# Experts in fours on 32-column quarters, each group gathering its own rows, with an indexed second pass for one expert

## The edit

Experts go in fours: each runs on a 32-column quarter of the array and takes at most 32 of its own rows. There is no sorted copy of all tokens: for each group of four TensorE gathers 128 columns, 32 for each expert, straight into the operand of gate and up, and does so for the next group while the present one is between its two matmul stages. One expert with 33 to 64 rows may exist: its number is computed, read into a register by the transfer queue, its three matrices are loaded a second time by that index, and a pass of its own (one quarter) handles its rows from 33 on. If two experts hold more than 32 rows, or one more than 64, a branch runs eight passes for every group of four. There are seven homes for experts instead of six; which one is loaded when, and what it waits for, is listed in order. The last group's matrices come in halves.

```diff
-WIN = 64
-WINDOWS = PAIRS // WIN
-TEAMS = EXPERTS // 2
-COLS = PAIRS + WIN
+WIN = 32
+WINDOWS = L // WIN
+QUADS = EXPERTS // 4
+OVER = QUADS
+ROUNDS = [0, OVER] + list(range(1, QUADS))
+ROUND_OF = {q: r for r, q in enumerate(ROUNDS)}
...
-HOMES = SLOTS + 2
+HOMES = SLOTS + 3
+FIRST_LOADS = HOMES - 1
+SEQUENCE = list(range(FIRST_LOADS)) + ["over"] + list(range(FIRST_LOADS, EXPERTS))
+HOME = {e: i % HOMES for i, e in enumerate(SEQUENCE)}
+BEFORE = {e: SEQUENCE[i - HOMES] for i, e in enumerate(SEQUENCE) if i >= HOMES}
...
-        xsT = cut(0, KT, COLS)
-
-        xw = cut(4608, 2 * KT, WIN).rearrange("p (u k) n -> p u k n", u=2)
+        home_5, home_6 = cut(0, 3, 2048), cut(6144, 3, 2048)
         mix_down = mixT[:].rearrange("p k t -> p (k t)").rearrange("p (k n) -> p k n", n=D)
-        far_down = cut(5632, 2, D)
-        tok_gate_up = tok[:].rearrange("p g (k n) -> p g k n", n=FE)
-        far_gate_up = cut(11264, 2, KT // 2, FE)
-        y_sb = rstd[:].rearrange("p a t -> p (a t)")
-        act_g = cut(7680, FE)
-        act_e = cut(7936, FE)
-        put = cut(8192, 2 * BLK, 2, WIN).rearrange("p (u b) h r -> p u b h r", u=2)
-        put_two = cut(14240, BLK, 2, WIN)
-        own_rows = sb("own_rows", [P, WINDOWS, TEAMS])[:]
-        turned = cut(10240, 2, 512)
-
-
-        put_both = cut(8192, 2 * BLK, 3, WIN).rearrange("p (u b) h r -> p u b h r", u=2)
-        act_turned = cut(10240, 2, FE)
-        put_turned = ((cut(10752, L), cut(11008, L)), (cut(8960, L), cut(13312, L)))
-        y_low = (cut(9216, 512), rstd[:].rearrange("p a t -> p (a t)"))
-        y_high = (cut(9728, 512), cut(14752, 512))
-        rank = sb("rank", [P, BLK, EXPERTS + 2])[:]
-        w_all = sb("w_all", [P, BLK, EXPERTS + 2])[:]
-        pick = cut(9216, BLK, PAIRS)
-        col_no = cut(13600, PAIRS)
-        strict = cut(14112, P)
-        tmp_cols = cut(14240, PAIRS)
+        xw = cut(12288, KT, P)
+        act_g = cut(13312, FE)
+        act_e = cut(13864, FE)
+        pick = cut(14120, BLK, 4, WIN)
+        put = cut(14376, BLK, 4, WIN)
...
             sp.wait_ge(tile_ready, IN_UNITS[4])
             load_gate_up(2)
             load_down(2)
+            sp.wait_ge(pv_done, 8)
+            load_gate_up(5)
+            load_down(5)
             sp.wait_ge(mo_done, 4)
             load_gate_up(1)
             load_down(1)
-            load_down(5)
-            load_quarter(5, 0, 1)
-            load_quarter(5, 1, 1)
             sp.wait_ge(mo_done, KT)
             load_gate_up(3)
             load_down(3)
...
             load_half(4, 0)
-            sp.wait_ge(gather_done, 1)
-            load_quarter(5, 0, 0)
-            sp.wait_ge(gather_done, 1 + KT)
-            load_quarter(5, 1, 0)
-            for team in range(HOMES // 2, TEAMS):
-                sp.wait_ge(gate_up_used, team - HOMES // 2 + 1)
-                if team == TEAMS - 1:
-                    for k_half in range(2):
-                        load_last_halves(k_half)
-                else:
-                    for e in (2 * team, 2 * team + 1):
+            sp.wait_ge(flags_ready, 2)
+            crowd = sp.value_load(over_i[0:1, 0:1], min_val=0, max_val=EXPERTS - 1)
+            for g, src in enumerate((gate_d, up_d)):
+                sp.dma_start(expert_half("over", g).unsqueeze(1), src[:, bass.ds(crowd, 1), :]
+                             ).then_inc(arrived[HOME["over"]], 16)
+            sp.dma_start(expert_down("over").unsqueeze(1), down_d[:, bass.ds(crowd, 1), :, :]
+                         ).then_inc(down_there[HOME["over"]], 16)
+            for q in range(1, QUADS):
+                later = [e for e in range(4 * q, 4 * q + 4) if e >= FIRST_LOADS]
+                if q < QUADS - 1:
+                    for e in later:
+                        sp.wait_ge(gate_up_used, round_of(BEFORE[e]) + 1)
                         load_gate_up(e)
-                sp.wait_ge(chunk_used, 2 * (team - HOMES // 2) + 2)
-                for e in (2 * team, 2 * team + 1):
-                    load_down(e)
+                        sp.wait_ge(chunk_used, round_of(BEFORE[e]) + 1)
+                        load_down(e)
+                    continue
+                sp.wait_ge(gate_up_used, max(round_of(BEFORE[e]) for e in later) + 1)
+                for half in range(2):
+                    k = slice(half * D, (half + 1) * D)
+                    for e in later:
+                        for g, src in enumerate((gate_d, up_d)):
+                            sp.dma_start(expert_half(e, g)[:, k], src[:, e, k]
+                                         ).then_inc(last_gate_up if half else arrived[HOME[e]], 16)
+                sp.wait_ge(chunk_used, max(round_of(BEFORE[e]) for e in later) + 1)
+                for half in range(2):
+                    d = slice(half * 512, (half + 1) * 512)
+                    for e in later:
+                        sp.dma_start(expert_down(e)[:, :, d], down_d[:, e, :, d]
+                                     ).then_inc(last_down if half else down_there[HOME[e]], 16)
...
+            def gather_tiles(q, tiles):
+
+                for j in tiles:
+                    for b in range(BLK):
+                        rhs = pick_over[:, b, :] if q == OVER else pick[:, b].rearrange("p e r -> p (e r)")
+                        at = (j % 4) * P
+                        last = pe.matmul(ps[:, 2 + j // 4, at:at + rhs.shape[1]], lhsT=tok[:, b, j * P:(j + 1) * P],
+                                         rhs=rhs, start=b == 0, stop=b == BLK - 1)
+                return last
...
+            def gate_up_tiles(q, tiles):
+
+                for k in tiles:
+                    for g, e in enumerate(experts_of(q)):
+                        at = slice(WIN * g, WIN * (g + 1))
+                        last = pe.matmul(ps[at, 0, :].rearrange("p (g n) -> p g n", g=2), lhsT=xw[:, k, at],
+                                         rhs=expert_gate_up(e, k), start=k == 0, stop=k == KT - 1, skip_group_check=True)
+                return last
...
+            def down_half(q, half):
+
                 for k in range(2):
+                    for g, e in enumerate(experts_of(q)):
+                        at = slice(WIN * g, WIN * (g + 1))
+                        last = pe.matmul(ps[at, 2 + half, :], lhsT=act_turned[:, k, at],
+                                         rhs=expert_down(e)[:, k, half * 512:(half + 1) * 512], start=k == 0, stop=k == 1,
+                                         skip_group_check=True)
                 return last
 
+            def combine(q, tiles):
+
+                for t in tiles:
+                    y = y_high if t // 4 else y_low
+                    last = pe.matmul(ps[:, 4 + t // 2, (t % 2) * L:(t % 2 + 1) * L],
+                                     lhsT=y[rows_of(q), (t % 4) * P:(t % 4 + 1) * P], rhs=put_turned[rows_of(q)],
+                                     start=False, stop=False, skip_group_check=True)
...
+            def gather(r):
+
+                pe.wait_ge(picked, r + 1)
                 for half in range(2):
+                    gather_tiles(ROUNDS[r], range(4 * half, 4 * half + 4)).then_inc(gathered, 1)
+
+            def expert_round(r):
+
+                q, late = ROUNDS[r], r == len(ROUNDS) - 1
+                gate_up_there(q)
+                pe.wait_ge(xw_ready, 2 * r + 1)
+                gate_up_tiles(q, range(4))
+                pe.wait_ge(xw_ready, 2 * r + 2)
+                if late:
+                    pe.wait_ge(last_gate_up, 128)
+                gate_up_tiles(q, range(4, KT)).then_inc(gate_up_used, 1)
+                pe.wait_ge(put_ready, r + 1)
+                turn_puts(q).then_inc(puts_turned, 1)
+                if not late:
+                    gather(r + 1)
+                pe.wait_ge(act_ready, r + 1)
+                pe.wait_ge(puts_taken, r + 1)
+                turn_acts(q).then_inc(acts_turned, 1)
+                down_weights_there(q)
+                pe.wait_ge(acts_taken, r + 1)
+                if not late:
+                    pe.wait_ge(xw_ready, 2 * r + 4)
+                down_half(q, 0).then_inc(low_done, 1)
+                if late:
+                    pe.wait_ge(low_taken, r + 1)
+                    for t in (0, 2):
+                        combine(q, (t, t + 1)).then_inc(comb_done, 1)
+                    pe.wait_ge(last_down, 64)
+                down_half(q, 1).then_inc(chunk_used, 1)
+                if not late:
+                    pe.wait_ge(low_taken, r + 1)
+                    combine(q, range(4))
+                pe.wait_ge(high_taken, r + 1)
+                if not late:
+                    combine(q, range(4, KT))
                 else:
+                    for t in (4, 6):
+                        combine(q, (t, t + 1)).then_inc(comb_done, 1)
...
-            pe.wait_ge(windows_ready, 2)
-            pe.wait_ge(pad_ready, 5)
+            pe.wait_ge(htr_taken_a, 4)
+            gather(0)
+            pe.wait_ge(flags_ready, 2)
```

(146 more changed lines are left out.)

473 lines of the change are left out of this document (155 added, 318 removed).

## What the kernel has to compute

```python
def hierarchical_moe(h, w_group, b_group, w_router, b_router, w_gate, w_up, w_down):
    t = h.reshape(-1, d)                                   # 256 tokens x 1024
    g_sel = jnp.argmax(t @ w_group + b_group, axis=-1)     # one of 4 groups
    ...
    top_v, top_i = lax.top_k(e_logits, TOPK_EXPERT)        # 2 of the 8 experts of the group
    w_top = jax.nn.softmax(top_v, axis=-1) * p_group[:, None]
    eid = g_sel[:, None] * EXPERTS_PER_GROUP + top_i
    comb = jnp.sum(jax.nn.one_hot(eid, N_EXPERTS) * w_top[..., None], axis=1)
    hg = jnp.einsum('nd,edf->nef', t, w_gate)              # 32 experts, 1024 x 256
    hu = jnp.einsum('nd,edf->nef', t, w_up)
    a = jax.nn.silu(hg) * hu * comb[:, :, None]
    y = jnp.einsum('nef,efd->nd', a, w_down)               # 256 x 1024 each
    return y.reshape(bsz, L, d)

def first_block(...):     # attention and linear-attention mixer, then the experts
    x = x + gate_m * hybrid_mixer(h, ...)
    h = rms_norm(x, g_ffn[l]) * (1.0 + scale_f) + shift_f
    x = x + gate_f * hierarchical_moe(h, ...)
    return rms_norm(x, g_final)

def second_block(...):    # HGRN2 and RG-LRU mixer, then a dense gated FFN
    ...
    return rms_norm_2(h, final_norm_w)

def reference(...):
    return second_block(first_block(...), ...)
```

## Baseline

| what | value |
|---|---|
| time, median of 3 | 793.87 us (792.7 to 794.21) |
| the profiled execution's own time | 791.91 us |
| its span | 790.0 us |
| TensorE busy (PE) | 756.2 us, 96% |
| VectorE, ScalarE, GpSimd busy | 356.8, 190.1, 55.9 us |
| bytes moved | 197.25 MB, mean 250 GB/s |
| one gate, up or down matrix of an expert | 1024.0 KB, about 16 to 19 us from issue to landing |
| chain that ended last | PE 81%, SP's queue 8%, DMA 4%, DVE 4%, ACT 2% |

### Its profile

The page is one execution under the profiler, slowest core; times in us unless marked ns, Lnnn a source line. Parts: engine busy times, 40 slices in busy tenths (PEclk is TensorE's granted clock), DMA queues, the critical chain, the costliest instruction groups (busy, mean ns, idle before and its releaser), DMA issues.

```text
span 790.0 us, 9772 instructions
## 1 busy us (share of the span) xinstructions
PE 756.2 (96%) x3941; PEld 503.1 (64%) x3941; DVE 356.8 (45%) x750; ACT 190.1 (24%) x420; POOL 55.9 (7%) x56
## 2 busy tenths in 40 slices
PE   5999999998999999999989999999999999999996
PEld 3687788786434343434334786788888888885442
DVE  2025567664622121212111876343575565658445
ACT  5113423542411110111011338123031111111002
POOL 2233553000000000000001000000000000000000
PEclk9999999999999999999999999998999999999999
DMA  9897995636959999999999962213155455352401
GB/s 350 277 361 261 358 341 182 222 138 245 367 224 416 415 419 412 417 417 415 416 411 373 369 230 106 66 42 107 41 189 196 156 164 190 131 213 107 160 27 56
DMA packets 76633, 197.25 MB, mean 250 GB/s; under 512 B 3264, under 2 KB 37417, under 8 KB 70185
## 3 DMA queue, kind: packets, MB, share of 16 engines
q1 hardware_dynamic: 75632, 195.37, 65.7%
q10 hardware_dynamic: 664, 0.80, 0.3%
q0 software_dynamic: 288, 0.41, 0.3%
HBM read 195.33 MB, written 1.05 MB: 249 GB/s over the span
## 4 chain that ended last, share of the span: by engine, by line
PE 81%; SPq 8%; DMA 4%; DVE 4%; ACT 2%; issue 1%; ACTq 0%; DVEq 0%
PE ps L1491 17%; PE ps L1213 10%; PE ps L757 8%; PE ps L1552 8%; PE ps L899 8%; PE ps L1287 5%; SPq L573 4%; PE ps L1127 4%; DMA arena<-in_w_up 2%; SPq L579 2%; DMA ring<-in_w_in 2%; PE ps L777 2%; PE ps L910 2%; PE ps L1296 2%; PE ps L1089 2%; PE ps L1099 2%
## 5 line engine op out<-in xcount | busy, mean ns | idle before, releaser
L1213 PE MATMUL ps<-ring,arena 128*64 128x512 f32 x352 | 77.6, 593 | 1.9 <-DMA ring<-in_w_up 1.8
L899 PE MATMUL ps<-hs,ring 128*128 128x256 f32 (+1 forms) x288 | 68.2, 391 | 2.9 <-DMA ring<-in_w_in 2.9
L899 PEld LDWEIGHTS ps<-hs,ring 128*128 128x128 f32 (+1 forms) x288 | 53.3, 190 | 15.2 <-issue 7.9
L1213 PEld LDWEIGHTS ps<-ring,arena 128*64 128x64 f32 x352 | 25.9, 137 | 52.0 <-issue 52.0
L2822 DVE SCALAR_TENSOR_TENSOR arena<-arena,own_rows,ps 128x256 f32<-128x256 f32 x16 | 7.7, 480 | 110.9 <-ACT arena L1885 110.9
L757 PE MATMUL ps<-hs,ring 128*128 128x256 f32 x240 | 53.1, 380 | 0.3 <-PE ps L757 0.3
L757 PEld LDWEIGHTS ps<-hs,ring 128*128 128x128 f32 x240 | 45.3, 190 | 6.9 <-issue 0.7
L1491 PE MATMUL ps<-ring,hs 128*128 128x256 f32 x176 | 41.7, 380 | 0.9 <-DVE xT L2697 0.9
L1491 PE MATMUL ps<-ring,mixT 128*128 128x256 f32 x176 | 41.7, 380 | 0.0
L1491 PE MATMUL ps<-arena,mixT 128*128 128x256 f32 x176 | 41.6, 379 | 0.0
L1287 PE MATMUL ps<-ring,arena 128*64 128x512 f32 x176 | 40.2, 598 | 1.0 <-issue 0.5
(11 more groups left out here) (490 smaller groups left out, 1261.7 us busy)
## 6 DMA issues: line engine op xcount, KB each, us to landing
ring<-in_w_down SPq DMA_DIRECT2D x23, 1024.0 KB, 19.0
ring<-in_w_gate_up SPq DMA_DIRECT2D x22, 1024.0 KB, 7.2
ring<-in_w_gate SPq DMA_DIRECT2D x20, 1024.0 KB, 16.3
ring<-in_w_up SPq DMA_DIRECT2D x20, 1024.0 KB, 17.4
ring<-in_w_ada SPq DMA_DIRECT2D x5, 3072.0 KB, 14.1
ring<-in_w_down SPq DMA_DIRECT2D x5, 2048.0 KB, 8.0
ring<-in_w_in SPq DMA_DIRECT2D x9, 1024.0 KB, 18.8
ring<-in_w_ada SPq DMA_DIRECT2D x16, 512.0 KB, 10.8
```

The costliest lines, as they stand in the source:

```text
L899: last = pe.matmul(o[0:n, 0:L], lhsT=w[:, k, lo:lo + n], rhs=h[:, k, :], start=k == 0, stop=k == KT - 1)
L1213: last = pe.matmul(ps[WIN * h:WIN * (h + 1), 0, :].rearrange("p (g n) -> p g n", g=2), lhsT=xw[:, u, k, :], rhs=expert_gate_up(2 * n + h, ...
```

## On the chip

The edit cost 1.6% of the run time.

The changed kernel takes 807.36 us (median of 9; 802.2 to 810.03) against 793.24 us before (median of 10): ratio 1.0159, 95% interval 1.0125 to 1.0193. It is slower by 14 us, under 2% but clear of noise, where 15 us less were forecast. The profiled execution took 804.42 us.

A forecast was written before the change was run, and what follows sets the result against it. Transfers were to bound the expert stage: 26 experts at 7.6 us from about 215 us, last sums at about 418 us instead of 436.03, minus 18 us, with 3 us given back: 779 us, 8 in 10 between 770 and 789.

The forecast's parts named there:

- TensorE leaves the path: Expert stage: TensorE needs some 11 us per four experts against 30 us of transfers, so transfers set the stage.
- a gate and up pass takes 3.4 us and a round some 11 us: TensorE, four experts: gate and up about 3.4 us, gather, down and combine 1.7 each, with waits some 11 us.
- homes are freed at about 213 us, and the stream runs from 215 us to 414 us with one pause of 3 us: Expert transfers: first pass frees homes at about 213 us; 26 experts at 7.6 us, 3 us pause before last quad.
- the last sums come 4 us after the last transfers, and the second block's first weights a transfer later: Stage end: transfers end at 414 us, last sums about 418; second block's first weights 7.6 us after the last expert.
- The rival that the forecast named: Expert stage: two experts hold over 32 rows, 64 passes of some 11 us, about 1,290 us; chance of slower 0.09.
- Half clock: TensorE restarting after long waits: 3 us given back, together with the second block's first weights.

## Afterwards

### Why the prediction was wrong

**The main cause.** Transfers set the length of the expert stage after the change, as forecast, but their stream stops twice, because the next expert's home among the seven is not yet free, and these two stops cost more than the freed TensorE gains. With the extra expert's pass (the one-quarter pass for the rows from 33 on of one expert) left out and its transfers kept, the stage was 9.3 us shorter, 800.64 us for the kernel instead of 807.36; with the last four experts loaded as their homes come free it was 8.4 us shorter (797.58 us, all of the computation kept); with both it was 16.1 us shorter, 792.4 us against 793.24 before the change. The stage had grown by 14.5 us.

**The forecast: TensorE leaves the path.** Right in direction. Its busy time fell from 756.2 to 713.2 us, four quarters ran in the 0.43 us of two halves, and from 270 to 395 us the transfers were full at 417 GB/s while TensorE was busy for 81 of these 125 us.

**The forecast: a gate and up pass takes 3.4 us and a round some 11 us.** This is the term that was mis-sized. A pass took 7.00 us at full clock and up to 9.4 us when the clock had fallen in the wait before; gather, down and combine took 3.5 to 3.7 us each instead of 1.7; and a round took some 19 us (231.01 to 250.01 us for the extra expert's). In the trace of before, 32 matmul instructions serve two experts, so four experts have 64; in fours at 0.43 us these are 6.9 us. The forecast set half of that.

**The forecast: homes are freed at about 213 us, and the stream runs from 215 us to 414 us with one pause of 3 us.** The experts' transfers ended at 443.6 us. By estimate from the rates of its stretches against 417 GB/s, the trace lost 28 us, of which the forecast had 3; of the 30 us some 5 are left unexplained. Between 215 and 240 us (312 GB/s) 6 us are lost: the first pass began at 210.16 and ended at 219 us, where a pass of 3.4 us would have ended near 213, and the queue then stood in front of a down matrix until 227.41 us. Between 250 and 270 us (251 GB/s) 8 us are lost: the extra expert's round, one quarter at work but 19 us long, stands in front of experts 4 to 7, which have arrived already and hold their homes. The forecast gave this round no time of its own. Between 395 and 410 us (117 GB/s) 11 us are lost, not 3, since the last four experts wait for the pass of the group before them, which takes 9.4 us, and only then is any of them issued. After 410 us (382 GB/s) it is 3 us more. Issuing the next expert's gate and up ahead of the queue's wait for a down matrix brought the rate to 389 GB/s or more up to 245 us, and then 255 to 265 us stood at 31 GB/s: 2 us of the stage won of the 8 expected, and none of the time (807.29 us).

**The forecast: the last sums come 4 us after the last transfers, and the second block's first weights a transfer later.** Both terms came, 30 us late as a whole: the last transfer of an expert landed at 443.6 us, the last sums began at 447.58 us, and the weights were there at 452.2 us. But without the pauses the first of them would not have held. In the kernel with the steadiest stream (no extra pass, last group streamed, issue one ahead; 787.32 us) the experts' transfers ended near 419 us, close to the forecast, and the last sums began at 433.11 us, 14 us behind them: the pass of the last group could start only at 414.19 us and took 9.70 us, and down and combine stand behind it. That kernel, which still lacks the extra pass, has a stage 4.3 us shorter than before, not the 15 us of the forecast.

**The rival that the forecast named** (two experts over 32 rows, and eight passes for each group) did not come: the trace holds nine passes, one for each group and one for the extra expert, the last in two halves.

**Half clock.** The forecast had given it 3 us together with the second block's first weights. With useless matmuls in the waits the stage was 4.0 us shorter (803.19 us), and the passes in the middle were shortened without gain, since the wait for the next weights grew in their place. It is a part of the loss, not the cause.

**What stays open.** How much the 3 MB of the extra expert cost by themselves. At 417 GB/s they are 7.5 us by estimate, but the kernel without them (797.2 us) lost a part of its gain to a wait of 12.9 us for the second block's first weights, which had no ring slot until the last group was done. Nor was the extra pass tried at another place in the order. And one order of the transfers was left out that bears on the pause of 250 to 270 us: the extra expert's own home was free again from 238 us (gate and up) and 246 us (down), but the next expert in it was issued only from 267.59 us on, behind two experts whose homes were still held. Its three transfers are 7.5 us by the same estimate, about what that pause lost. So it is shown that the pass in front of held homes costs the 9 us, and not that another order of loading could not win them back.

### What to carry to other kernels

When an engine is taken off the path and transfers become the bound, work out for every buffer the time at which it is set free, from the measured length of the whole round: a short piece of work placed ahead of data that has already arrived holds that data's buffers, and can stop the transfers for as long as they have no other free buffer next in line (here a round of 19 us cost 9 us of the stage). A wait of a whole group for the pass of the group before it, at the end of a stream, is a pause of about that pass (here 9.4 us of pass, 8.4 us of the stage); issue each transfer as its own buffer comes free. And count instructions per unit of work in the trace before scaling a pass: half the columns did not mean half the time here, with the moving side the same 512 columns.

### What the runs showed of the hardware

A matmul pass on one 32-column quarter takes as long as on all four: 6.98 us for 16 instructions on one quarter against 7.00 us for 64 on four. The granted clock fell to its lower level, 1.2 GHz (0.50 of full from 395 to 400 us), after a wait of 8.9 us, and the first steps of the next pass took 0.86 us instead of 0.43.

The transfers held 417 GB/s over the 125 us from 270 to 395 us from HBM to one core. The Trainium skill (DMA: Bandwidth & Descriptors, Specifications) gives 435 GB/s as the ceiling of the fabric and about 358 GB/s as the limit of HBM for a core: the trace, with one core at work, is under the first and well over the second, and the measurement decides.
